# A hybrid decoder step: output projection and pooling map one slot later in the mixer's software pipeline

### What is the reference?

```python
hn = rmsnorm(x, norm1_w)
proj = hn @ w_in                                  # [z 1536 | xBC 2048 | dt 24 | v 512]
xbc = silu(causal_dwconv(xbc, conv_buf, conv_w, conv_b))   # width 4
dt = softplus(dt_raw + dt_bias); a = -exp(a_log)
# ssd_scan, chunks of 128 positions, 24 heads x 64, 4 groups, state 64
acum = cumsum(dtc * a); decay = exp(where(causal, diff(acum), -inf))
cb = einsum('bclgn,bcsgn->bclsg', cc, bc)
y_diag = einsum('bclsgr,bcsgrp->bclgrp', cb * decay * dtc, xc)
h = chunk_decay * h + einsum('bclgn,bclgr,bclgrp->bcgrpn', bc, decay_to_end * dtc, xc)
y_off = einsum('bclgn,bcgrpn,bclgr->bclgrp', cc, h_in, exp(acum))
y_ssd = rmsnorm_by_group((y_diag + y_off + d_skip * xs) * silu(z), ssd_norm_w)
# pool_mixer: means over 2/4/8/16 positions minus the token, linear map of each group, scale
y_pool = einsum('btgc,gcd->btgd', m, pool_w) * pool_scale
x = x + concat([y_ssd, y_pool]) @ w_out
```

### What was edited?

Output projection, residual and the reading and writing of its rows come one slot later (chunk c - 2 in slot c), in the first half of the slot, with the last chunk behind the loop. The pooling map moves from the end of the even slot into the odd slot. Both now take their banks from the ring 4 and 5, which is held in one list in program order; each entry waits for the reader of the entry two before. The transposes of hn move from banks 6 and 7 to 3 and 2, the channel transposes all to bank 6, and the dt and sum products to bank 7. VectorE takes the convolution in pairs of channel groups with their taps alternating, and does the first three mixes of a slot without taps between them. The four copies of the decay to the end become two on ScalarE, and the weighing of x on GpSimd comes two halo steps later. ScalarE's queue is reordered to match. The waits on the banks and buffers follow the new order.

```diff
@@ -690,9 +689,6 @@
             cur = nxt
         WIN.append(cur)
     LASTSUM = [0, 2, 5, 9]
-
-    GPOS = (0, 1, 2, 3, 4, 6, 8, 10, 11, 12)
-    ZPOS = (5, 7, 9)
     SLOTS = range(-4, NCH + 1)
...
@@ -706,16 +702,27 @@
         t = c // 2 + 1
         return t if 0 <= t < NT1 else None
 
-    def proj_place(c, pos):
-
-        n = 13 * (c + 4) + pos
-        m = n - 2
-        while m >= 0:
-            pc, pp = m // 13 - 4, m % 13
-            if (pp in ZPOS and is_chunk(pc + 1)) or (pp in GPOS and next_tile(pc) is not None):
-                return 4 + n % 2, (pc, pp)
-            m -= 2
-        return 4 + n % 2, None
+
+
+    PROJ = []
+    for c in SLOTS:
+        for what, i in (("g", 0), ("o", 0), ("g", 1), ("o", 1), ("g", 2), ("z", 0), ("g", 3), ("p", 0), ("g", 4), ("p", 1),
+                        ("z", 1), ("g", 5), ("g", 6), ("z", 2), ("g", 7), ("g", 8), ("g", 9), ("x", 0), ("x", 1)):
+            if (what == "g" and next_tile(c) is not None) or (what == "z" and is_chunk(c + 1)) or \
+                    (what == "o" and is_chunk(c - 2)) or (what == "p" and is_chunk(c) and c % 2):
+                PROJ.append((what, c, i))
+            elif what == "x" and c == NCH:
+                PROJ.append(("o", c + 1, i))
+
+    def proj_bank(what, c, i):
+        return 4 + PROJ.index((what, c, i)) % 2
+
+    def await_bank(e, what, c, i):
+
+        n = PROJ.index((what, c, i)) - 2
+        if n >= 0:
+            w, pc, pi = PROJ[n]
+            wait(e, *((res_dve, pc - 2, pi) if w == "o" else (proj_free, w, pc, pi)))
 
     def y_bank(c, b):
...
@@ -861,29 +868,25 @@
             if not is_chunk(c):
                 return
             j = c % 2
+            await_bank(e, "o", c + 2, hh)
             if hh == 0:
                 wait(e, y_dve, c, "ycat", 2)
-                wait(e, win_act, c // 2, 3)
+                wait(e, proj_free, "p", c | 1, 1)
             for kc in range(16):
                 lhs = ycatS[:, kc, :] if kc < 12 else ycatP[:, kc - 12, j * 128:(j + 1) * 128]
-                m = e.matmul(ps[:, 3 - hh, :], lhs, w_out_sb[:, kc, hh * 512:(hh + 1) * 512], start=kc == 0, stop=kc == 15)
+                m = e.matmul(ps[:, proj_bank("o", c + 2, hh), :], lhs, w_out_sb[:, kc, hh * 512:(hh + 1) * 512], start=kc == 0, stop=kc == 15)
             m.then_inc(*out_mm.did(c, hh))
 
         def hn_transpose(e, c, half):
             if not is_chunk(c):
                 return
-            s = c - 4
             if half == 0:
                 wait(e, norm_act, c, "xn")
-                wait(e, hn_dve, c - 1, 0)
-                wait(e, ssd_dve, s, "state", 0)
-                wait(e, chan_act, s // 2 + 1, "tok", 2 * (s % 2))
-            else:
-                wait(e, hn_dve, c - 1, 1)
-                wait(e, ssd_dve, s, "state", 1)
+            wait(e, hn_dve, c - 1, half)
+            wait(e, y_dve, c - 5, "ycat", 1 + half)
             for i in range(4):
                 kc = half * 4 + i
-                m = e.transpose(ps[:, 6 + half, i * 128:(i + 1) * 128], xin[:, kc * 128:(kc + 1) * 128], ident[:])
+                m = e.transpose(ps[:, 3 - half, i * 128:(i + 1) * 128], xin[:, kc * 128:(kc + 1) * 128], ident[:])
             m.then_inc(*hn_tr.did(c, half))
 
...
@@ -891,12 +894,12 @@
             t = next_tile(c)
             if t is None:
                 return
-            psb = ps[:, 6 + (q % 2), :].bitcast(BF16)
+            psb = ps[:, 6, :].bitcast(BF16)
             if q % 2 == 0:
                 wait(e, ssd_dve, c, "state", 0)
-                wait(e, dt_dve, t, "bias") if q else wait(e, dt_dve, t - 1, "acum")
+                wait(e, chan_act, t, "tok", 1) if q else wait(e, chan_dve, t - 1, "Bz")
             else:
-                wait(e, hn_dve, c + 4, 1)
+                wait(e, chan_act, t, "tok", q - 1)
             for i in range(4 if q < 3 else 2):
                 wait(e, chan_act, t, 4 * q + i)
                 for j in range(2):
...
+                e.matmul(ps[:, 7, 0:2 * H], tri[:], dtA[:])
+                e.matmul(ps[:, 7, 2 * H:4 * H], ones[:], dtA[:]).then_inc(*dt_mm.did(t, "acum"))
 
         def pool_proj(e, c, half):
-            if c % 2 or not is_chunk(c):
+
+            if not is_chunk(c) or c % 2 == 0:
                 return
             t = c // 2
+            await_bank(e, "p", c, half)
             if half == 0:
                 wait(e, win_dve, t)
-                wait(e, chan_act, t + 1, "tok", 1)
-                wait(e, hn_dve, c + 4, 1)
-                wait(e, ssd_dve, c, "state", 1)
-            else:
-                wait(e, dt_dve, t + 1, "bias")
-                wait(e, ssd_dve, c, "state", 0)
             for g in (2 * half, 2 * half + 1):
-                m = e.matmul(ps[:, 7 - half, (g % 2) * T1:(g % 2 + 1) * T1], pw16[:, g, :], mT16[:, g, :])
+                m = e.matmul(ps[:, proj_bank("p", c, half), (g % 2) * T1:(g % 2 + 1) * T1], pw16[:, g, :], mT16[:, g, :])
             m.then_inc(*pool_mm.did(t, half))
 
         def cb_mm(e, c):
...
@@ -960,47 +959,49 @@
                 group_mm(e, c, 0)
                 yoff_mm(e, c, 0)
                 yoff_mm(e, c, 1)
-                group_mm(e, c, 1)
+                out_proj(e, c - 2, 0)
                 decay_mm(e, c, 2)
                 yadd_mm(e, c, 0)
                 ydiag_mm(e, c, 0)
-                group_mm(e, c, 2)
+                group_mm(e, c, 1)
                 yoff_mm(e, c, 2)
                 decay_mm(e, c, 3)
                 ydiag_mm(e, c, 1)
-                group_mm(e, c, 3)
+                out_proj(e, c - 2, 1)
                 decay_mm(e, c, 4)
                 yadd_mm(e, c, 1)
                 ydiag_mm(e, c, 2)
-                group_mm(e, c, 4)
+                group_mm(e, c, 2)
                 decay_mm(e, c, 5)
                 ydiag_mm(e, c, 3)
                 gate_mm(e, c, 0)
-                y_transpose(e, c - 1, 0)
                 yadd_mm(e, c, 2)
                 ydiag_mm(e, c, 4)
-                group_mm(e, c, 5)
+                y_transpose(e, c - 1, 0)
+                group_mm(e, c, 3)
+                ydiag_mm(e, c, 5)
                 y_transpose(e, c - 1, 1)
-                ydiag_mm(e, c, 5)
                 state_mm(e, c, 0)
                 state_mm(e, c, 1)
+                pool_proj(e, c, 0)
+                group_mm(e, c, 4)
+                pool_proj(e, c, 1)
                 gate_mm(e, c, 1)
                 y_transpose(e, c - 1, 2)
+                chan_transpose(e, c, 2 * (c % 2))
+                group_mm(e, c, 5)
+                hn_transpose(e, c + 4, 0)
                 group_mm(e, c, 6)
-                chan_transpose(e, c, 2 * (c % 2))
-                out_proj(e, c - 1, 0)
                 gate_mm(e, c, 2)
-                hn_transpose(e, c + 4, 0)
                 hn_transpose(e, c + 4, 1)
                 group_mm(e, c, 7)
-                out_proj(e, c - 1, 1)
                 group_mm(e, c, 8)
-                chan_transpose(e, c, 1 + 2 * (c % 2))
                 small_mm(e, c)
                 group_mm(e, c, 9)
-                pool_proj(e, c, 0)
-                pool_proj(e, c, 1)
+                chan_transpose(e, c, 1 + 2 * (c % 2))
                 cb_mm(e, c + 1)
+            for hh in range(2):
+                out_proj(e, NCH - 1, hh)
             for q in range(4):
                 if q < 2:
...
@@ -1029,6 +1030,19 @@
             wait(e, dt_dve, t, "nacum")
             e.activation(s, s, AF.Exp).then_inc(*ssd_act.did(t, "sm"))
 
+        def end_scales(e, c):
+
+            if c % 2 or not is_chunk(c):
+                return
+            t = c // 2
+            e.wait_ge(*ssd_act.after(t, "sm"))
+            wait(e, ssd_pool, c - 3, "decay")
+            for a in range(2):
+                src = sm[t % 2][a * 64:(a + 1) * 64, 2, :].rearrange("p (j jj x) -> p j jj x", j=2, jj=2)
+                dst = cdecH[t % 2][a * 64:(a + 1) * 64, :, :].rearrange("p j (jj r) -> p j jj r", jj=2)
+                m = e.activation(dst, src[:, :, :, 6 * a:6 * a + 6], AF.Copy)
+                m.then_inc(*ssd_act.did(t, "cdecH", 0) if a == 0 else ssd_act.did(t, "cdecH"))
+
         def decay_exp(e, c, k):
             if not is_chunk(c):
                 return
...
@@ -1195,45 +1209,47 @@
             for c in SLOTS:
                 exp_sums(e, c)
                 decay_exp(e, c, 0)
+                end_scales(e, c)
                 group_tap(e, c, 0)
                 decay_exp(e, c, 1)
                 hn_square(e, c + 4)
+                decay_exp(e, c, 2)
                 group_tap(e, c, 1)
-                decay_exp(e, c, 2)
                 rstd(e, c)
                 y_scale(e, c - 1, 1)
+                decay_exp(e, c, 3)
                 group_tap(e, c, 2)
-                decay_exp(e, c, 3)
-                group_tap(e, c, 3)
                 decay_exp(e, c, 4)
-                group_tap(e, c, 4)
                 decay_exp(e, c, 5)
                 softplus(e, c)
                 gate_silu(e, c, 0)
                 group_silu(e, c, 0)
```

(170 more changed lines are left out.)

34 lines of the change are left out of this document (15 added, 19 removed).

### What did one profiled run look like?

The page is one execution under the profiler, slowest core; times in us unless marked ns, Lnnn a source line. Parts: engine busy times, 40 slices in busy tenths (PEclk is TensorE's granted clock), DMA queues, the critical chain, the costliest instruction groups (busy, mean ns, idle before and its releaser), DMA issues. The chain is left out here.

```text
span 1585.8 us, 29569 instructions; the slowest of 8 cores (1573.7 to 1585.8 us)
## 1 busy us (share of the span) xinstructions
PE 1119.8 (71%) x8103; PEld 664.1 (42%) x8103; DVE 922.8 (58%) x1670; ACT 845.8 (53%) x1850; POOL 427.3 (27%) x842
## 2 busy tenths in 40 slices
PE   0140036777787777878777787289499999997997
PEld 0030014555554555545455554144244444443543
DVE  0026735666567675656767664069339839935872
ACT  0120026675565667556565743278438838844751
POOL 5006511222212132221313230545106405401310
PEclk9965558999999999999999999589799999998999
DMA  9944400001110111111010001599631022022002
GB/s 132 159 88 164 165 28 28 14 29 41 41 42 1 41 41 42 41 41 42 2 41 28 28 28 54 118 201 156 108 107 54 2 97 64 1 82 72 1 9 95
DMA packets 45157, 100.21 MB, mean 63 GB/s; under 512 B 7041, under 2 KB 22073, under 8 KB 44884
## 3 DMA queue, kind: packets, MB, share of 16 engines
q0 software_dynamic: 20832, 30.07, 13.1%
q1 hardware_dynamic: 22340, 60.89, 12.3%
q10 hardware_dynamic: 1824, 7.37, 1.2%
HBM read 103.90 MB, written 25.56 MB: 82 GB/s over the span
## 5 line engine op out<-in xcount | busy, mean ns | idle before, releaser
L1985 PE MATMUL ps<-hn2T,w_up_sb 128*128 128x512 bf16 x1408 | 310.6, 381 | 5.1 <-DVE hn2T L1745 5.1
L1738 DVE SCALAR_TENSOR_TENSOR A<-R,vecB,A 128x512 f32<-128x512 f32 x352 | 243.4, 748 | 35.5 <-ACT A L1880 29.1
L1306 DVE SCALAR_TENSOR_TENSOR Acc<-Rst,vecA,Acc 128x256 f32<-128x256 f32 x384 | 192.9, 504 | 82.6 <-POOL halo L1505 52.8
L1985 PEld LDWEIGHTS ps<-hn2T,w_up_sb 128*128 128x128 bf16 x1408 | 136.6, 98 | 168.4 <-issue 9.5
L742 PE MATMUL ps<-hnT,WA 128*128 128x256 bf16 x1280 | 177.3, 286 | 9.4 <-ACT Acc L1063 8.3
L1861 POOL COPY halo<-R 128x2 f32<-128x2 f32 x176 | 86.5, 491 | 344.7 <-ACT R L1879 341.8
L1793 PE MATMUL ps<-w_dn_sb,actT 128*128 128x512 bf16 x704 | 157.3, 383 | 21.0 <-DMA w_dn_sb<-w_down 20.0
L1879 ACT ACTIVATE R<-ps 128x512 f32<-128x512 f32 x176 | 105.0, 597 | 71.9 <-PE ps L1985 59.9
L742 PEld LDWEIGHTS ps<-hnT,WA 128*128 128x128 bf16 x1280 | 125.7, 103 | 32.8 <-issue 11.5
L1880 ACT ACTIVATE A<-ps,vecB 128x512 f32<-128x512 f32 x176 | 136.1, 773 | 0.0
L1041 ACT ACTIVATE EM<-ps,nacum 128x128 bf16<-128x128 f32 x384 | 110.6, 394 | 4.5 <-PE ps L774 4.1
(11 more groups left out here) (253 smaller groups left out, 2063.3 us busy)
## 6 DMA issues: line engine op xcount, KB each, us to landing
w_up_sb<-w_up POOLq DMA_DIRECT2D x10, 1024.0 KB, 51.8
xin<-x_p SPq DMA_DIRECT2D x16, 512.0 KB, 4.5
xres<-x_p SPq DMA_DIRECT2D x16, 512.0 KB, 4.1
x2s<-xres SPq DMA_DIRECT2D x16, 512.0 KB, 2.9
xb<-x2s SPq DMA_DIRECT2D x16, 512.0 KB, 6.3
xr<-x2s SPq DMA_DIRECT2D x16, 512.0 KB, 4.7
y_p<-xr SPq DMA_DIRECT2D x16, 512.0 KB, 2.7
Hb<-st_ssm SPq DMA_DIRECT2D x12, 512.0 KB, 3.8
```

What stands on the lines that cost most here:

```text
L1306: e.scalar_tensor_tensor(Acc[n % 6][:], Rst[n % 4][:, k:k + T1], cw(k, gi), Acc[n % 6][:], ALU.mult, ALU.add).then_inc(*conv_dve.did(n, k))
L1738: e.scalar_tensor_tensor(At(half, fc), Rt(half, fc)[:, k:k + T2], fw(k, cc), At(half, fc), ALU.mult, ALU.add).then_inc(*up_dve.did(t, fc, ...
L1985: m = e.matmul(ps[:, 2 * half + fc % 2, :], w_up_sb[:, kc, cc * 128:(cc + 1) * 128], hn2T[:, kc, :], start=kc == 0, stop=kc == 7)
```

### How long did it take before?

| | |
|---|---|
| time, median of 3 runs | 1587.85 us (1584.84 to 1588.53) |
| profiled execution, time / span of its slowest core | 1587.34 / 1585.8 us |
| spans of the 8 cores | 1573.7 to 1585.8 us |
| mean granted clock of TensorE, slowest core | 0.901 |
| busy over the span | PE 71%, DVE 58%, ACT 53%, POOL 27% |
| PE matmuls busy from 320 to 400, 560 to 640, 800 to 880 us | 61.20, 59.78, 63.58 of 80 us |
| DVE busy in the same stretches | 53.56, 55.49, 54.65 us |
| ACT busy in the same stretches | 54.79, 54.73, 50.59 us |

### What was predicted before the run?

The prediction took TensorE's queue to set the mixer's pace, through program-order waits for VectorE or ScalarE. Gross gain 112 us, less 64 and 8, gave 40 us less: 1547 us, range 1508 to 1592 us.

### Did it help?

Slower: a run takes 4.4% more time than it did.

The changed kernel took 1657.49 us (median of 4 runs, 1652.76 to 1658.74) against 1586.82 us for the kernel before in the same session: a ratio of 1.044 with a 95% interval of 1.0416 to 1.0465. It is 71 us slower. Some executions of these kernels, in which the cores of one die show a lower clock, take 3 to 7% longer; the ratios leave them out, and so does the time given for the last run, which only cuts GpSimd's operations. The spans of its 8 cores are 1631.4 to 1657.1 us, their mean granted clock 0.873 to 0.882, where it was 0.901 to 0.907.

A forecast was written before the change was run, and what follows sets the result against it.

The forecast's parts named there:

- four waits of TensorE: Mixer: 123 us of program-order waits; forecast removes 27 (ycatS eviction), 26 (pooling map), 35 (mixes), 10 (hn transposes).
- the 47.7 us for the mixes: Mixer, before the diagonal products: wait should mostly go, since mixes no longer queue behind taps; 35 us taken.
- both stops: Output projection's second half and first gate projection wait for residuals: 4.3 us in 15 slots, 64 us lost.
- The first price: Second half of output projection waits for gating, three scalings and a mix: at least 2.9 us after the diagonal products.
- The second price: First gate projection waits for gating and second residual: 1.4 us a slot.
- 14 us of clock: Chunk products: eight pooling-map stops go, each saving 1.7 us of lower clock behind it, 14 us gained.
- the forecast's own 1.7 us: Clock cost per stop: 4.5 us at granted clock 0.62 behind it, (1 - 0.62) x 4.5 = 1.7 us.
- 8 us of smaller new waits: Later part of a slot: less TensorE work covers ScalarE's taps, silus and copies; 0.5 us a slot, 8 us lost.
- The forecast's strongest other way: Later part of each slot ScalarE-bound, TensorE losing 5 us there: adds 68 us, about 1615 us; slower overall given 0.17.

### Why was the prediction wrong?

The forecast was 1547 us, 40 us faster; measured were 1657.49 us, 71 us slower. The main cause is that the two residual additions (the reads of the two halves of the output projection out of PSUM) stand too late in VectorE's queue. Since the output projection now takes its banks from the two-bank ring of the projections, those additions are what frees the banks, and TensorE stood still for 3.8 us at the second half of the output projection and again at the first gate projection: 24 stops, 91.6 us, and the matmuls behind them ran at a lower clock. With both additions moved ahead in VectorE's queue, and nothing else altered, the kernel took 1561.16 us, 96 us less.

**The waits that the change removes: right in the sum, in part by luck.** The forecast took 98 us from four waits of TensorE (for the last eviction of ycatS, the scaled pooling map, the mixes, which are the products of decay and CB, and x_tok). All four went, from 123 us to about 2. But of the 47.7 us for the mixes, of which the forecast took 35 because they no longer queue behind taps, 25.2 us came back when both additions were moved ahead and the stops were gone. The mixes were early in the changed kernel in part because TensorE stood still elsewhere, and because they were shorter: 0.42 and 0.29 us against 0.65 and 0.54 before, since GpSimd's large operations ran while VectorE waited. What the taps alone are worth was not measured.

**The new stops: right in mechanism, wrong in size.** The forecast named both stops and priced them at 2.9 and 1.4 us a slot, 64 us. They measured 3.8 and 3.9 us, 12 times each, 91.6 us in all. The first price (gating, three scalings, residual) left out the fourth mix, the wait for its exponential (0.28 us) and the hand-offs between engines, 0.28 us before the gating and 0.52 us from the end of the residual to the first matmul; the scalings took 1.07 us instead of the 1.5 priced. The second price was the larger error: it took only gating and residual, and the rest as ready. But VectorE's queue also has two mixes there, 0.77 us of the stop, and their exponentials come from ScalarE, behind a tap of its own, out of matrices that TensorE finishes just before it stops: VectorE had the first of them 1.26 us into the stop. Then come 0.53 us to the first matmul. The second stop does not hang on the first: with the first addition moved ahead and GpSimd's two large operations cut to one head, the first stop was gone and the second still 3.5 us. With the second addition alone moved ahead the kernel took 1598.55 us, 59 us less; with the first alone 1623.45 us, 34 us less.

**The clock: the wrong sign.** The forecast gave back 14 us of clock for the long stops that the change removes, each of about 3.6 us priced at 1.7 us of clock, and charged nothing for the stops that it makes, which it took for shorter (2.9 and 1.4 us). Here a stop of 3.78 us was followed by 3.85 us at a granted clock of 0.60, and one of 3.84 us by 3.59 us at 0.50. With the stops filled by useless matmuls, and the additions as late as ever, the matmuls behind ran at 1.00 and the kernel took 1621.53 us: 36 us of the loss are the clock behind the stops. The Trainium skill, TensorE: Matmul & The Clock Gate, section What's actually happening, says that "the default state is throttled, and activity releases the throttle", and the filled stops agree with it. With the forecast's own 1.7 us charged for each of the 24 stops as well, its clock term would have been a loss of 41 - 14 = 27 us instead of a gain of 14.

**The rest of the slot: undersized.** The forecast allowed 8 us of smaller new waits. In the 14 or so slots they came to 62 us: all of TensorE's waits in the changed kernel are 182 us, of which 92 are the two stops and 2 the remains of the four, so 88 are others, where there were 26 before. The largest are transposes waiting for silus (16.7 us before, 31.0 after) and the second gate projection waiting for its ring bank (11.4 us), then waits for the sums, the copies of v and the evictions of y. They do not come from the stops: with both additions moved ahead about 86 of these 88 us were still there. Which part of the change makes them was not tested. The forecast's strongest other way, a later half of the slot bound by ScalarE with 68 us lost, was right in direction and not the main cause: the waits for silus stayed at 31 us with the additions moved ahead, and that kernel was still 25 us faster than the one before.

**The sum.** Over 14 slots: -121 us of the four waits, +92 of the two stops, +62 of smaller ones, and (76.5 - 70.6) x 7 = +41 us because the same matmuls run at a lower clock: +74 us, against 71 measured. The forecast had -98, +64, +8 and -14. So the stops are the largest term of the slowdown, while the largest errors of the forecast are the clock (55 us) and the smaller waits (54 us), then the size of the stops (28 us).

**What hid part of it.** With the first addition alone moved ahead the second stop grew from 3.9 to 5.9 us, because a mix of VectorE (bf16, both inputs in SBUF) came to run beside GpSimd's weighing of x and decay of the state: 3.53 us instead of 0.51. With those two cut to one head, which leaves that computation out, the kernel took 1586.04 us instead of 1623.45; the same cut with the additions left late took 1644.25 us. With both additions moved ahead the split mix takes as long again, 0.79 us a half on average, and TensorE waits 25.2 us for mixes; GpSimd's part in that was not cut there, so what is still to be had is not measured. The Trainium skill, SBUF — State Buffer, section Who interferes with whom, says that a VectorE instruction with two SBUF inputs contends with a GpSimd instruction that reads SBUF, and that issue order decides which of the two blocks. The trace agrees: the mix began 0.86 us after the first of GpSimd's operations and ended with the second, after 3.53 us.

Not separated by a run: what the alternating taps and the decay copies on ScalarE are worth by themselves. They are in every run above, the kernel that is 25 us faster included.

### What carries over to other kernels?

When an accumulation is moved into a shared ring of banks, the instruction that reads it out becomes part of the ring: move it in its own engine's queue as well, to the first place where its input is ready, and follow the chain ahead of it across every engine: here the second residual stood behind exponentials of ScalarE, whose input TensorE makes only just before it stops. Price a stop of TensorE by its length and by the matmuls at half clock behind it, on both sides of the sum: two stops of 3.8 us a slot cost 96 us here, while three waits of 1.3 to 1.7 us in 13.4 us left the clock at 1.00. And when a stop is removed, look at what now runs side by side: a queue that stood still may have kept two engines apart.

### What did the runs show of the hardware?

- Useless work can pay: 15 matmuls of 128x512 ahead of each stop, 390 in all, made the kernel 36 us faster, since the work behind them ran at a granted clock of 1.00 instead of 0.60 and 0.50.
- A split bf16 mix of VectorE with both inputs in SBUF, 0.51 us by itself, took 3.53 us while GpSimd ran two elementwise operations of 2.76 and 1.52 us. Its mean over the mixer was 289 ns a piece in the changed kernel, 808 with the first addition moved ahead, 786 with both, and 302 with the first moved ahead and GpSimd's operations cut.
